# Four small edits around TensorE's waits in a decoder layer: taps, chunk order, weight loads and the last block

### What does this kernel compute?

```python
x = x + 0.5 * swiglu(rmsnorm(x, g1), w1g, w1u, w1d)          # D 1024, hidden 2816
z = rmsnorm(x, gm) @ w_in + b_in
u = z[..., :C] * sigmoid(z[..., C:2 * C])                    # C 512
c = silu(layernorm(depthwise_causal_conv(u, w_dw, b_dw)))    # 31 taps
q = multiscale_pool(z[..., 2 * C:])                          # windows 2, 4, 8, 16
x = x + concat(c, q) @ w_out + b_out
x = x + 0.5 * swiglu(rmsnorm(x, g2), w2g, w2u, w2d)
y = rmsnorm(x, gf)                                           # swiglu = (silu(x wg) * (x wu)) wd
```

### Which lines change?

There are four edits. In the first group's second gate stage, three chunks instead of two are made tile by tile before the order turns to chunk by chunk. Eight taps instead of ten are done ahead of the first output stage, and the last two units of that gate stage take three taps instead of two. In the second output stage GpSimd issues no weight load; it waits for the stage's last block but one and then issues them all. The last block is squared by halves, multiplied by the gain by halves as these come, scaled by the inverse on VectorE (first half) and ScalarE (second half), and stored by halves on two queues.

```diff
 def gu_order(f, G):
...
     if (f, G) != (0, 1):
-        return [(j, t) for t in range(nt) for j in (0, 1)] + [(j, t) for j in range(2, JC) for t in range(nt)]
+        m = 3 if (f, G) == (1, 0) else 2
+        return [(j, t) for t in range(nt) for j in range(m)] + [(j, t) for j in range(m, JC) for t in range(nt)]
...
+LAST = ("d2", NB - 1)
...
+        def store_half(e, i):
...
+            for k, (kind, r0, p0, nr) in enumerate(segments(LAST[1])):
+                dst = {"p": yp, "s": ys}[kind]
+                e.dma_start(out=dst[r0:r0 + nr, i * 512:(i + 1) * 512], in_=scaled[p0:p0 + nr, i * 512:(i + 1) * 512]).then_inc(d_last[i].s, 16)
...
         @block.scalar
...
+            def first_half():
...
+                e.wait_ge(v_x.s, v_x.at((LAST, 0)))
+                e.activation(out=csq_t[0][0:rows, :], in_=stage(LAST)[0:rows, 0:512], func=AF.Square, accum_out=ss_h[0:rows, 0:1]).then_inc(a_hs.s, 1)
+            def last_block():
...
+                e.wait_ge(v_x.s, v_x.at((LAST, 1)))
+                e.activation(out=csq_t[1][0:rows, :], in_=stage(LAST)[0:rows, 512:1024], func=AF.Square, accum_out=ss[0:rows, n:n + 1]).then_inc(a_ss.s, 1)
...
+                e.wait_ge(v_hs.s, v_hs.at(0))
+                e.activation(out=sd[0:rows, n:n + 1], in_=ss[0:rows, n:n + 1], func=AF.Sqrt, scale=1.0 / D, bias=ss_h[0:rows, 1:2]).then_inc(a_sd.s, 1)
+                e.wait_ge(v_hx.s, v_hx.at(1))
+                e.wait_ge(v_rs.s, v_rs.at(LAST))
+                x = scaled[0:rows, 512:1024]
+                e.activation(out=x, in_=x, func=AF.Copy, scale=rs[0:rows, n:n + 1]).then_inc(a_hy.s, 1)
...
+                store_half(e, 1)
...
         @block.vector
...
-                    if i == 1 and f == 1 and (G, b) != (0, BLOCKS[0][-1]):
+                    if v == LAST:
+                        last_half(i)
+                    elif i == 1 and f == 1 and (G, b) != (0, BLOCKS[0][-1]):
                         finish(v)
...
+            def last_half(i):
...
+                e.tensor_tensor(out=scaled[0:rows, cols], in0=stage(LAST)[0:rows, cols], in1=gb2[0:rows, cols], op=ALU.mult).then_inc(v_hx.s, 1)
+                if i == 0:
...
+                    e.tensor_scalar(out=ss_h[0:rows, 1:2], in0=ss_h[0:rows, 0:1], scalar1=1.0 / D, scalar2=EPS, op0=ALU.mult, op1=ALU.add).then_inc(v_hs.s, 1)
+                    return
+                inverse(LAST)
...
+                x = scaled[0:rows, 0:512]
+                e.tensor_scalar(out=x, in0=x, scalar1=rs[0:rows, n:n + 1], scalar2=None, op0=ALU.mult).then_inc(v_y.s, 1)
...
-            conv(10)
+            conv(8)
             out_phase(0)
             for i, (j, t) in enumerate(gu_order(1, 0)):
...
-                    conv(2)
+                    conv(3 if i >= 42 else 2)
...
         @block.gpsimd
...
             cast_until(("wd", 1, 0, 2))
-            for b in BLOCKS[1][1::2]:
-                e.wait_ge(pe_d.s, pe_d.at(("o", b, 1)))
-                cast_load()
+            e.wait_ge(pe_d.s, pe_d.at(("o", BLOCKS[1][-2], 1)))
             cast_load(len(WEIGHTS))
...
         @block.sync
...
             for b in last:
-                store_last(b)
+                if ("d2", b) != LAST:
+                    store_last(b)
+            e.wait_ge(v_y.s, v_y.at(LAST))
+            store_half(e, 0)
```

More of the change, by code:

```diff
@@ L271, in build_program @@
         rs = sb("rs", (128, len(VISITS)))
+        ss_h = sb("ss_h", (128, 2))
         dd16 = sb("dd16", (128, 16))
@@ L356, in out_pieces @@
                 return []
+            if v == LAST:
+                return []
             if v[0] == "d2":
@@ L365, in build_program @@
         d_new = sig("d_new", ["ncp", "npp", "ncs", "nps"], 16)
+        d_last = [sig(f"d_last{i}", range(2), 16) for i in range(2)]
         pe_g = sig("pe_g", UNITS)
@@ L379, in build_program @@
         a_b = sig("a_b", [u for u in UNITS if u[0] == "z"])
+        a_hs = sig("a_hs", range(1))
+        a_hy = sig("a_hy", range(1))
+        v_hs = sig("v_hs", range(1))
+        v_hx = sig("v_hx", range(2))
         a_ss = sig("a_ss", VISITS)
@@ L399, in build_program @@
         v_y = sig("v_y", [v for v in VISITS if v[0] == "d2"])
+        scaled = gb1
         conv_order = [(G, c, k) for G in range(2) for p in (0, 2) for k in range(4 * CV[G], CONV_W) for c in (p, p + 1)]
@@ L721, in deviation @@
                 e.activation(out=sd[0:rows, n:n + 1], in_=ss[0:rows, n:n + 1], func=AF.Sqrt, scale=1.0 / D, bias=epsc[0:rows, 0:1]).then_inc(a_sd.s, 1)
+            def first_half():
+                rows = rows_of(LAST[1])
+                e.wait_ge(v_x.s, v_x.at((LAST, 0)))
+                e.activation(out=csq_t[0][0:rows, :], in_=stage(LAST)[0:rows, 0:512], func=AF.Square, accum_out=ss_h[0:rows, 0:1]).then_inc(a_hs.s, 1)
+            def last_block():
+                n = VNO[LAST]
+                rows = rows_of(LAST[1])
+                e.wait_ge(v_x.s, v_x.at((LAST, 1)))
+                e.activation(out=csq_t[1][0:rows, :], in_=stage(LAST)[0:rows, 512:1024], func=AF.Square, accum_out=ss[0:rows, n:n + 1]).then_inc(a_ss.s, 1)
+                e.wait_ge(a_ss.s, a_ss.at(LAST))
+                e.wait_ge(v_hs.s, v_hs.at(0))
[4 more added lines that the diff above has]
+                e.activation(out=x, in_=x, func=AF.Copy, scale=rs[0:rows, n:n + 1]).then_inc(a_hy.s, 1)
+                e.wait_ge(a_hy.s, a_hy.at(0))
+                store_half(e, 1)
             def evacuate(v):
@@ L817, in down_phase @@
                         store_y(b - 1)
+                    if (f, G) == (1, 1) and b == BLOCKS[1][-2]:
+                        first_half()
+                    if (f"d{f + 1}", b) == LAST:
+                        last_block()
+                        continue
                     deviation((f"d{f + 1}", b))
@@ L1124, in out_phase @@
                 normalise(v)
+            def last_half(i):
+                n = VNO[LAST]
+                rows = rows_of(LAST[1])
+                cols = slice(i * 512, (i + 1) * 512)
+                e.wait_ge(v_x.s, v_x.at((LAST, i)))
+                e.tensor_tensor(out=scaled[0:rows, cols], in0=stage(LAST)[0:rows, cols], in1=gb2[0:rows, cols], op=ALU.mult).then_inc(v_hx.s, 1)
+                if i == 0:
+                    e.wait_ge(a_hs.s, a_hs.at(0))
+                    e.tensor_scalar(out=ss_h[0:rows, 1:2], in0=ss_h[0:rows, 0:1], scalar1=1.0 / D, scalar2=EPS, op0=ALU.mult, op1=ALU.add).then_inc(v_hs.s, 1)
+                    return
+                inverse(LAST)
+                e.wait_ge(v_hx.s, v_hx.at(0))
+                x = scaled[0:rows, 0:512]
+                e.tensor_scalar(out=x, in0=x, scalar1=rs[0:rows, n:n + 1], scalar2=None, op0=ALU.mult).then_inc(v_y.s, 1)
             def finish(v):
@@ L1309, in _ @@
             for b in last:
-                store_last(b)
-            for x in (*d_st, d_old, d_new):
+                if ("d2", b) != LAST:
+                    store_last(b)
+            e.wait_ge(v_y.s, v_y.at(LAST))
+            store_half(e, 0)
+            for x in (*d_st, d_old, d_new, *d_last):
                 e.wait_ge(x.s, x.total())
```

### Where does the old version spend its time?

One profiled execution on the slowest core, in us unless ns is written; L12 is line 12 of the kernel. 1 busy time (PEld: TensorE's weight loads), 2 busy tenths in 40 slices (PEclk: granted clock), 3 DMA queues, 4 the chain that ended last, 5 costly groups with the idle time before them and its releaser, 6 DMA issues.

```text
span 1200.4 us, 18867 instructions; the slowest of 8 cores (1193.9 to 1200.4 us)
## 1 busy us (share of the span) xinstructions
PE 1170.5 (98%) x6460; PEld 615.9 (51%) x6460; DVE 637.9 (53%) x787; ACT 401.0 (33%) x685; POOL 98.7 (8%) x178
## 2 busy tenths in 40 slices
PE   6999999999999999999999999999999999999997
PEld 4444444454466666444664444444444566666443
DVE  4133222221398899868387788898567322221232
ACT  6268411234413211152644313211456411111111
POOL 1100000010110110001100111111000100000000
PEclk8999999999999999999999999999999999999999
DMA  8999943379655654324975999667249984444221
GB/s 208 192 222 195 197 73 91 108 147 194 110 105 106 106 106 71 88 99 114 199 121 176 217 147 143 108 107 129 90 129 237 252 148 72 72 72 72 80 94 47
DMA packets 44650, 157.31 MB, mean 131 GB/s; under 512 B 5760, under 2 KB 6912, under 8 KB 44528
## 3 DMA queue, kind: packets, MB, share of 16 engines
q0 software_dynamic: 25136, 90.68, 46.3%
q1 hardware_dynamic: 13200, 43.71, 12.1%
q10 hardware_dynamic: 6224, 21.71, 4.6%
HBM read 211.60 MB, written 36.37 MB: 207 GB/s over the span
## 4 chain that ended last, share of the span: by engine, by line
PE 91%; DMA 4%; ACT 2%; issue 2%; DVE 1%; SPq 0%; ACTq 0%; DVEq 0%; POOLq 0%
PE psg L480 30%; PE psu L485 30%; PE psd L518 26%; PE psd L562 2%; DMA sb_stg<-xp 1%; PE pst L574 1%; PE psd L539 1%; DMA sb_stg<-xr 1%; DMA xr<-sb_stg 1%; DMA sb_w<-wgu 1%; ACT sb_xn L719 0%; PE psd L582 0%; DVE sb_stg L932 0%; ACT sb_xa L774 0%; PE psg L593 0%
## 5 line engine op out<-in xcount | busy, mean ns | idle before, releaser
L518 PE MATMUL psd<-sb_w,sb_h 128*128 128x512 bf16 (+1 forms) x1496 | 326.2, 379 | 0.0
L908 DVE TENSOR_TENSOR sb_h<-psu,sb_sg 128x368 bf16<-128x368 f32 (+1 forms) x220 | 132.0, 600 | 268.8 <-PE psu L485 253.7
L684 ACT ACTIVATE sb_sg<-psg 128x368 f32<-128x368 f32 (+1 forms) x220 | 115.6, 525 | 414.0 <-PE psg L480 413.8
L518 PEld LDWEIGHTS psd<-sb_w,sb_h 128*128 128x128 bf16 (+1 forms) x1496 | 147.6, 99 | 171.7
L480 PE MATMUL psg<-sb_xb,sb_w 128*128 128x368 bf16 x1200 | 211.5, 319 | 0.3 <-ACT sb_sg L693 0.3
L485 PE MATMUL psu<-sb_xb,sb_w 128*128 128x368 bf16 x1200 | 211.5, 319 | 0.0
L480 PE MATMUL psg<-sb_xa,sb_w 128*128 128x512 bf16 x800 | 189.9, 380 | 5.8 <-ACT sb_xa L727 4.5
L485 PE MATMUL psu<-sb_xa,sb_w 128*128 128x512 bf16 x800 | 189.8, 380 | 0.0
L719 ACT ACTIVATE sb_xn<-sb_stg 128x1024 bf16<-128x1024 f32 (+1 forms) x68 | 71.7, 1055 | 268.2 <-DVE sb_stg L932 261.0
L485 PEld LDWEIGHTS psu<-sb_xb,sb_w 128*128 128x128 bf16 x1200 | 117.4, 98 | 69.6
L480 PEld LDWEIGHTS psg<-sb_xb,sb_w 128*128 128x128 bf16 x1200 | 117.1, 98 | 70.3 <-issue 0.7
(11 more groups left out here) (101 smaller groups left out, 570.1 us busy)
## 6 DMA issues: line engine op xcount, KB each, us to landing
sb_w<-wgu POOLq DMA_DIRECT2D x88, 512.0 KB, 14.1
sb_w<-wd POOLq DMA_DIRECT2D x44, 512.0 KB, 5.2
xr<-sb_stg ACTq DMA_DIRECT2D x32, 512.0 KB, 4.5
sb_stg<-xr SPq DMA_DIRECT2D x32, 512.0 KB, 6.2
sb_stg<-xp SPq DMA_DIRECT2D x30, 512.0 KB, 10.0
xr<-bout POOLq DMA_DIRECT2D x16, 512.0 KB, 8.3
sb_w<-win POOLq DMA_DIRECT2D x12, 512.0 KB, 17.0
yp<-sb_stg SPq DMA_DIRECT2D x8, 512.0 KB, 2.6
```

What stands on the lines that cost most here:

```text
L518: ins = e.matmul(psd[DNO[x] % 2][0:rows, :], lhsT=h[:, j, c0:c0 + rows], rhs=flat_w(n0, flat), start=(j == 0), stop=(j == JC - 1))
L684: e.activation(out=dst[:, 0:N], in_=psg[UNIT_NO[u] % 2][:, 0:N], func=AF.Silu).then_inc(a_g.s, 1)
L908: e.tensor_tensor(out=h[:, j, c0:c0 + N], in0=psu[UNIT_NO[u] % 2][:, 0:N], in1=sg_t[k][:, 0:N], op=ALU.mult).then_inc(v_un.s, 1)
```

### How fast was the old version?

| what | value |
|---|---|
| time, median of 3 | 1203.58 us (1203.35 to 1336.71) |
| profiled execution, its own time | 1202.07 us |
| its span, slowest of 8 cores | 1200.4 us (the cores 1193.9 to 1200.4) |
| TensorE busy | 1170.5 us, 98% of the span |
| VectorE, ScalarE, GpSimd busy | 637.9, 401.0, 98.7 us |
| store xr<-sb_stg, 512 KB, median to landing | 4.5 us |
| load sb_stg<-xr, 512 KB, median to landing | 6.2 us |
| load sb_w<-wgu, 512 KB written, median to landing | 14.1 us |
| start of one gate or up group of eight matmuls to the next, second network | 1.73 us (tile of 512), 1.24 us (tile of 368) |
| one convolution tap on VectorE (L959, xb) | 1295 ns |

### What did the forecast say?

The prediction took TensorE, busy for 98% of the span, as the bound; 1.9 + 1.5 + 4.5 + 1.1 = 9.0 us at most, taken as 8, gave 1195.5 us, range 1190.5 to 1201 us.

### Faster or slower?

Run time went down by 0.83%.

The changed kernel takes 1193.67 us (median of 4, 1192.53 to 1195.29) against 1203.86 us before: 0.9917 of it, with a 95% interval from 0.9898 to 0.9935. A few executions were longer because the cores of one die were granted a lower clock (1336.71 us, one of the four of before); the ratios and intervals leave these out and the medians do not, so a ratio can differ a little from the quotient of two medians. The cores' spans are 1188.5 to 1193.4 us now, 4.9 us apart, where before they were 1193.9 to 1200.4 us, 6.5 us apart.

A forecast was written before the change was run, and what follows sets the result against it.

The forecast's parts named there:

- three waits of TensorE taken away: First output stage 1.9 us, ScalarE's copy on the first tile about 1.5 us, second output stage 3.0 us.
- The weight loads: Second output stage: without weight loads there, the 3.0 us wait and about 1.5 us of slow matmuls go; 4.5 us.
- The slow matmuls behind the stall: Second output stage, last block: four matmuls took 1.57 us against 1.02 us; about 1.5 us goes over the block.
- Taking a microsecond off the sum: Whole kernel: 8 us taken instead of 9.0 us at most, since not every core need have the same stall.
- The taps: First output stage: two taps fewer on VectorE, at 1.3 us each, remove TensorE's 1.9 us wait.
- the chunk order: Gate stage, first tile: a third chunk gives TensorE 3.5 us of work beside the awaited copy, gaining about 1.5 us.
- The last block by halves: Kernel end: halving the last square (1.06 us) and last product (1.28 us) gives about 1.1 us.
- The way to a slower kernel: Second gate stage: delayed weights land later than wanted, costing about a chunk's wait and ending near 1208 us.

### Why was the prediction right?

The forecast was 1195.5 us, 8 us faster, by three waits of TensorE taken away and a shorter end; measured were 1193.67 us and 10.2 us. The main cause is the weight loads that ran beside the second output stage: taking them out as the only edit made the kernel 0.995 of before (0.9937 to 0.9963), about 6 us (medians 1198.76 and 1205.71 us); with them alone put back, the changed kernel took 1200.4 us, 0.9961 of before (0.9948 to 0.9973), where the whole change had measured 0.9917.

**The weight loads, forecast 4.5 us, measured 4.97 us on the slowest cores.** The forecast read a store of 12.0 us and a load of 13.5 us on the chain of waits and put them down to the weights that shared the DMA engines. This held. A staging tile of an early block must be stored and then loaded again for the block six later. In the changed kernel the store of the stage's second block was issued at 908.58 us and the sum that needs the tile's next block started at 930.07 us, without waiting, so store and load have 21.5 us together:

```profile
908.58 0.33 ACTq L455 DMA_DIRECT2D xr<-sb_stg  x1
...
930.07 0.69 DVE L975 SCALAR_TENSOR_TENSOR sb_stg<-psd,sb_stg 128x512 f32<-128x512 f32 x1
```

Without weight loads they take 7.2 + 6.1 = 13.3 us at the median; before, this pair took from 909.23 to 934.90 us, 25.7 us, and TensorE stood. In the stretch from 895 to 945 us the queues of before used 41.1% (weights), 27.9% and 27.6% (loads and stores) of the same 16 engines, together nearly all. The median store took 7.2 us with the loads out of the stage, 12.8 to 16.2 us beside four of them and 21.8 us beside eight, which made the kernel 1.0018 of before. The Trainium skill, page "DMA: Bandwidth & Descriptors", section "Issuing engines are not separate DMA queues", says that transfers started by ScalarE, SyncE or GpSimd run on the same 16 engines and interleave; the trace agrees. Whether the engines or the memory behind them is what is full, no run here separates.

**The slow matmuls behind the stall, forecast 1.5 us within those 4.5, measured 1.7 us, on one core.** Before, on the slowest core, the last block's 16 matmuls took 5.14 us (935.91 to 941.05 us, where the next work begins), after 3.45 us (931.97 to 935.42 us). TensorE had stood 2.30 us just before, and the granted clock of 935 to 941 us was 0.72, a mix of the two levels of 2.4 and 1.2 GHz; after the change, without the stall, it was 1.00. At the lower level four matmuls took 1.91 us instead of 1.03:

```profile
937.27 1.91 PE L562 MATMUL psd<-sb_xa,sb_q 128*80 128x512 bf16 x4
```

The Trainium skill, page "TensorE: Matmul & The Clock Gate", section "What's actually happening", gives these two levels, and the row agrees. On two other cores of before, with waits of 1.79 and 2.51 us and of 0.98 and 2.60 us, the stage took 40.14 and 39.42 us, all but 0.3 us of the excess being the waits themselves: the clock stayed at 1.00 there, so its fall is not certain at such a length.

**Taking a microsecond off the sum was the step that was off.** The four terms summed to 9.0 us, and 8 was forecast because not every core need have the stall. On the slowest cores the four measured 10.05 us, each within 0.5 us of its forecast (2.07, 1.63, 4.97 and 1.38 us against 1.9, 1.5, 4.5 and 1.1). It is true that the stalls differed: before, three cores of eight took 39.4 to 40.5 us in the stage and five took 36.2 to 37.8 us, against 35.5 us without the loads. But those three were the slowest cores of the execution (1198.6, 1199.8 and 1200.4 us), and the metric is the slowest core, so it gains what the stalled ones lose. The other five gained 0.6 to 2.2 us there, and four of them another 0.4 to 1.1 us in what follows, where TensorE had waited 0.2 to 0.9 us for the late last block ahead of a transpose; none had been free of the loads' cost.

**The taps, forecast 1.9 us, measured 2.07 us, and the chunk order, forecast 1.5 us, measured 1.63 us.** Two taps fewer on VectorE ahead of the first output stage, and a third chunk of work beside the awaited copy, were each to remove one wait; by the amounts given the first output stage, and the stretch from there to the second, became shorter on the slowest cores. With these two edits alone put back, the changed kernel took 1197.53 us (ratio 0.9941), and waits of 1.90 and 1.48 us, as before the change, stood at the same two places again. The two taps that moved to the end of the gate stage cost nothing: behind them, in the stretch from 818 to 900 us, TensorE was busy for 81.54 us before and 81.53 us after.

**The last block by halves, forecast 1.1 us, measured 1.38 to 1.43 us.** From the last sum on VectorE to the end of a core's span it took 7.84 to 7.92 us on the eight cores before and 6.43 to 6.50 us after. On the slowest cores the arithmetic became 0.95 us shorter (3.97 to 3.02 us), a little under the forecast, since the half square took 0.63 us against 1.06 for the whole, and the half product 0.72 us against 1.28, more than half in each case. The rest, 0.4 us, lies behind the last product, where only the stores remain, now by halves on two queues; the forecast had left them out. This edit was read from the traces and not run by itself.

**The way to a slower kernel did not come.** The feared slower kernel was one in which the held-back weights land later than the second gate stage wants them. They took 25.4 us at the median to land on the slowest core, against 15.2 us before, but TensorE did not wait for them: it was busy for all 158 us from 942 to 1100 us, and on every core for at least 159.95 of the 160 us from 940 us on.

### What carries over to other kernels?

In this kernel weight prefetches were not free where the DMA engines were already busy: in a stage that stores and reloads its blocks, look at how long a store and a load take beside the prefetch and compare their sum with the time until the buffer is needed again; here moving four loads out of such a stage was worth 5.0 us on the slowest core, as much as the other three edits together (2.07 + 1.63 + 1.38 = 5.08 us). Where the metric is the slowest of several cores, read every core's trace: a stall that three cores of eight have counts in full. A short wait for one engine's copy or queue of work (1.5 to 2 us here) can be removed by reordering work of the same amount, and what it brings can nearly be read from the wait itself (waits of 1.90 and 1.48 us, gains of 2.07 and 1.63 us).

### What did the runs show of the hardware that was not expected?

- Averaged over the cores, the cost rises faster than the number of loads: above the 35.5 us that the stage takes with none, four loads put back into the changed kernel cost 4.1 us and eight 11.6 us, while two cores of eight paid nothing for the four. On the slowest core it is about in proportion, 6.9 and 13.7 us. A fixed slack past which every further delay is paid, here the 21.5 us that a store and its load have together, would fit; it was not tried by itself.
- A megabyte of weights (as written; they are read as float32 and written as bfloat16) took twice the engine time of a megabyte of plain rows: before, in 895 to 945 us, 3.28 MB took 41.1% of the engines (12.5% per MB) and 8.79 MB of loads and stores 55.5% (6.3% per MB). Counted by the bytes read they are alike.
- The length of a wait alone did not decide whether TensorE's granted clock fell behind it. It fell behind a wait of 1.98 us (with four loads put back; 0.57 in the 4 us that followed, and 1.65 us for the next four matmuls instead of 1.03) and behind 2.30 us (before) and 5.15 us (with eight loads); it did not fall behind 2.60 us (before) and 3.30 us (with eight loads; 1.00 in the 4 us that followed).
